# Stacked sample product in retention, moved SSD steps, an early odd norm and a row scale read from a PSUM bank

## What was changed

- Retention: the four 32-row products of `sample_out` become one product over 96 rows. Its operand `sps` holds the sample scores repeated four times along the columns, as high parts in two blocks of rows (two copies on ScalarE) and the rest in the third (one subtraction on GpSimd); the other operand is `vst`, which `updates` reads already.
- SSD: the 8 masked copies `bm` are made in three steps instead of all in step 0; `decayed` is moved later in group 0 and, for five states of group 1, ahead of `sx(1)`; of group 1's state updates, 3 to 7 move into the output tiles. TensorE finishes one output tile before the others.
- Odd norm: the product `norm(2)` stands after five of eight steps of the first two tiles, and ScalarE and VectorE take its result before they split further chunks.
- Last retention head: the gates, the inverse and the normalisation stand earlier, and the output's second half is ordered by tile.
- End: ScalarE writes the row scale first into the bank for VectorE, then into `rstd` for GpSimd; VectorE scales six tiles instead of five, and there are four stores instead of five.

```diff
-OWN_LAST = (5, 6, 7)
+BM_STEPS = {1: (0, 1), 2: (2, 3, 4), 3: (5, 6, 7)}
+OWN_LAST = (6, 7)
+        sps = nc.alloc_sbuf_tensor_at("sps", [P, 4, NS], F32R, offset=at_sst)
...
             sp.wait_ge(y_pool, 2)
-            sp.dma_start(y_out[:, 5:7, :], hF[:, 5:7, :]).then_inc(y_stored, 16)
-            sp.wait_ge(y_ready, 5)
-            sp.dma_start(y_out[:, 4:5, :], hF[:, 4:5, :]).then_inc(y_stored, 16)
-            sp.wait_ge(y_pool, 3)
-            sp.dma_start(y_out[:, 7:8, :], hF[:, 7:8, :]).then_inc(y_stored, 16)
-            sp.wait_ge(y_stored, 16 * 5)
+            sp.dma_start(y_out[:, 6:8, :], hF[:, 6:8, :]).then_inc(y_stored, 16)
+            sp.wait_ge(y_ready, 6)
+            sp.dma_start(y_out[:, 4:6, :], hF[:, 4:6, :]).then_inc(y_stored, 16)
+            sp.wait_ge(y_stored, 16 * 4)
...
         TensorE, even_out:
-            tiles([t, t + 1], y_even, (ylo_ready, 0), CHUNK + 4, 2 * CHUNK)
+            tiles([t, t + 1], y_even, (ylo_ready, 0), CHUNK + 4, CHUNK + 6)
+            tiles([t], y_even, (ylo_ready, 0), CHUNK + 6, 2 * CHUNK)
+            for i in range(1, 2):
+                tiles([t + i], y_even, None, CHUNK + 6, 2 * CHUNK)
...
         TensorE, retention and odd_out:
             def sample_out(h):
-                for quad in QUAD:
-                    last = mm(out[quad, 0:w], Sp[0:NS, hg % 2, TP + P:BLK], rvA[0:NS, h, 2, :], start=True, stop=True)
+                pe.wait_ge(vst_ready, hg + 1)
+                pe.wait_ge(sps_ready, h + 1)
+                last = mm(out[:, 0:w], sps[STACK].rearrange("p a t -> p (a t)"), vst[STACK, 0:CV], start=True, stop=True)
...
-            tiles([O, O + 1], operand_of(2), (xlo_ready, 2 * KD))
+            tiles([O, O + 1], operand_of(2), (xlo_ready, 2 * KD), 0, 5)
             norm(2)
+            tiles([O, O + 1], operand_of(2), (xlo_ready, 2 * KD), 5, KD)
...
             updates(CH - 1, LATE_STATES)
+            t, own = START["odd_out"], 2 * CH - 2
+            tiles([t], y_odd, (ylo_ready, 16), CHUNK, own)
             back("r", CH - 1, AH + CH - 1)
-            out_rest("odd_out", y_odd, (ylo_ready, 16))
+            for i in (1, 2):
+                tiles([t + i], y_odd, None, CHUNK, own)
+            tiles([t], y_odd, (ylo_ready, 16), own, 2 * CHUNK)
...
         ScalarE:
+                if n == 4:
+                    s.do(act(mb("norm4")[:, 0:T], rstd[:], ACT.Exp, scale=-0.5), rstd_ready)
                 s.do(act(rstd[:], rstd[:], ACT.Exp, scale=-0.5), rstd_ready)
...
+            def samples_high(h, hg):
+                wait_empty(eng, f"rsc{h}")
+                for row in (ROW[0], ROW[2]):
+                    s.do(act(sps[row], bc(Sp[0:NS, hg % 2, TP + P:BLK], 1, 4), ACT.Copy), sps_hi)
...
-            split(last_chunk(O + 1) + 3)
             norm(2)
+            split(last_chunk(O + 1) + 3)
-            norm(2)
...
                 product(f"ro0{h}", num[:, hg % 2, 0, 0:CV])
                 if h > 1:
                     back("r", h - 2, y_odd)
+                if h + 1 == CH:
+                    for i in range(2 * h - 1, 2 * h + 2):
+                        gate(i)
+                    log_and_exp()
...
         VectorE, SSD:
-                    decayed(0, range(3, 5))
                 if i == SI0 + 3:
-                    decayed(0, range(5, NB))
+                    decayed(0, range(3, 6))
+                if i == PAIRS - 1:
+                    decayed(0, range(6, NB))
...
             si(1)
+            decayed(1, range(5))
             sx(1)
...
-            decayed(1, range(3))
             for b_ in range(3):
                 su(1, b_)
             group_norm(1)
-            decayed(1, range(3, NB))
-            for b_ in range(3, NB):
-                su(1, b_)
-            out_tiles("even_out", 1)
+            decayed(1, range(5, NB))
+            def last_states(i):
+                for b_ in {0: range(3, 6), 1: range(6, NB)}.get(i, ()):
+                    su(1, b_)
+            out_tiles("even_out", 1, last_states)
...
         VectorE, the end:
-                do(tt(hF[:, i, :], xT[:, i, :], rstd[:], ALU.mult), y_ready)
+                do(tt(hF[:, i, :], xT[:, i, :], mb("norm4")[:, 0:T], ALU.mult), y_ready)
...
         GpSimd:
+            def samples_low(h, hg):
+                eng.wait_ge(sps_hi, 2 * h + 2)
+                do(tt(sps[ROW[1]], bc(Sp[0:NS, hg % 2, TP + P:BLK], 1, 4), sps[ROW[0]].bitcast(F32), ALU.subtract), sps_ready)
```

More of the change, by code:

```diff
@@ L565, in build @@
         vst_hi, vst_ready = sem("vst_hi"), sem("vst_ready")
+        sps_hi, sps_ready = sem("sps_hi"), sem("sps_ready")
         xt_ready, xst_hi, bst_hi = sem("xt_ready"), sem("xst_hi"), sem("bst_hi")
@@ L1235, in _ @@
             updates(CH - 1, LATE_STATES)
+            t, own = START["odd_out"], 2 * CH - 2
+            tiles([t], y_odd, (ylo_ready, 16), CHUNK, own)
             back("r", CH - 1, AH + CH - 1)
-            out_rest("odd_out", y_odd, (ylo_ready, 16))
+            for i in (1, 2):
+                tiles([t + i], y_odd, None, CHUNK, own)
+            tiles([t], y_odd, (ylo_ready, 16), own, 2 * CHUNK)
+            for i in (1, 2):
+                tiles([t + i], y_odd, None, own, 2 * CHUNK)
+            tiles([t + 3], y_odd, None, CHUNK, 2 * CHUNK)
+            for half in range(2):
+                out_part("odd_out", half, range(4, KD), y_odd)
             ffn(1)
@@ L1551, in _ @@
                     back("a", AH - 1, y_even)
[L1552 to L1555, removed]
+                if i in BM_STEPS:
+                    if i == 1:
+                        for j in range(2):
+                            eng.wait_ge(pout_out[j], 16 * (AH // 2))
+                        eng.wait_ge(blo_ready, BG)
+                    for b in BM_STEPS[i]:
                         s.do(act(bm[STACK, b], bst[STACK].bitcast(F32), ACT.Copy, scale=mine[STACK, b:b + 1]), bm_ready)
@@ L1601, in _ @@
             O = START["odd"]
+            norm(2)
             split(last_chunk(O + 1) + 3)
-            norm(2)
             log_and_exp()
@@ L1625, in _ @@
                 step(h, 0)
-                for i in ((2 * h - 1, 2 * h) if h else (0,)):
-                    gate(i)
-                log_and_exp()
+                if h + 1 < CH:
+                    for i in ((2 * h - 1, 2 * h) if h else (0,)):
+                        gate(i)
+                    log_and_exp()
                 if h and h + 2 <= CH:
@@ L1643, in _ @@
                     s.do(act(vst[row, 0:CV], rvA[0:NS, h, 2, :], ACT.Copy), vst_hi)
+                samples_high(h, hg)
+                if h + 1 == CH:
+                    inverse(hg - 1)
                 step(h, 3)
-                if h:
+                if h and h + 1 < CH:
                     inverse(hg - 1)
@@ L1648, in _ @@
                     keys("r", h + 1, hg + 1)
-            gate(15)
-            log_and_exp()
             split(R_OUT + 3 + 3)
@@ L1683, in low, with out_tiles @@
                        op0=ALU.mult, op1=ALU.subtract), xlo_ready)
-            def out_tiles(phase, n):
+            def out_tiles(phase, n, behind=None):
                 for i in range(KD):
@@ L1694, in out_tiles @@
                     eng.sem_inc(x_ready, 1)
+                    if behind is not None:
+                        behind(i)
                     if i:
@@ L2109, in _ @@
                     do(tt(xws[ROW[2], :], xt[0:NS, :], xws[ROW[0], :].bitcast(F32), ALU.subtract), xws_ready)
-                    decayed(0, range(3, 5))
                 if i == SI0 + 3:
-                    decayed(0, range(5, NB))
+                    decayed(0, range(3, 6))
+                if i == PAIRS - 1:
+                    decayed(0, range(6, NB))
+                    settle()
                 if i == PAIRS - 1:
@@ L2224, in _ @@
                     statistics("r", h - 1, hg - 1)
+                if h + 1 == CH:
+                    normalise("r", h - 1, hg - 1)
                 step(h, 3)
@@ L2228, in _ @@
                     front("r", h + 1, hg + 1)
-                if h:
-                    normalise("r", h - 1, hg - 1)
+                    if h:
+                        normalise("r", h - 1, hg - 1)
+            back("r", CH - 2)
             split(R_OUT + 3 + 3)
-            back("r", CH - 2)
             sample_out(CH - 1)
@@ L2324, in heads @@
                     do(tt(vst[ROW[2], 0:w], values(h), vst[ROW[0], 0:w].bitcast(F32), ALU.subtract), vst_ready)
+                    settle()
+                    samples_low(h, hg)
                     settle()
@@ L2456, in _ @@
             eng.wait_ge(xg_ready, KD)
-            eng.wait_ge(rstd_ready, 5)
+            eng.wait_ge(rstd_ready, 6)
             for i in OWN_LAST:
```

## The program it belongs to

```python
# SSD, per chunk (layer 0)
y = einsum('bgels,bsgep->blgep', M, xc) + einsum('blgn,bgepn->blgep', cc, S) * exp(acum)[..., None]
S_new = S * exp(a_last)[..., None, None] + einsum('bsgep,bsgn->bgepn', xc * w[..., None], bc)
yg = (y + D_skip * xs) * silu(z); yb = yg * rsqrt(mean(yg * yg) + EPS) * b_norm_g
# retention, per head (layer 1)
s = einsum('blhd,bshd->bhls', qc, kc) * intra
o = einsum('bhls,bshv->blhv', s, vc) + einsum('blhd,bhdv->blhv', qc, S) * cross
S_new = S * chunk_decay + einsum('bshd,bshv->bhdv', kc * into, vc)
y = head_norm(o, norm_g) * silu(g)
# end
y = rmsnorm(x, norm_final_g)
```

## The kernel as it stood

| what | us |
|---|---|
| median of 3 runs (lowest to highest) | 1007.3 (1007.22 to 1008.68) |
| the profiled execution | 1007.24 |
| its span in the trace | 1005.1 |
| TensorE (PE) busy | 978.2 |
| VectorE (DVE) busy | 751.2 |
| ScalarE (ACT) busy | 571.7 |
| GpSimd (POOL) busy | 359.6 |

### One profiled run, no edit

How to read it: one execution, slowest core, us unless ns; L and a number is a source line. 1 busy time by engine, 2 the same in 40 slices (tenths; PEclk the granted TensorE clock), 3 DMA queues, 4 the chain that set the end, 5 groups by cost and what they waited for, 6 DMA issues and landing times.

```text
span 1005.1 us, 19190 instructions
## 1 busy us (share of the span) xinstructions
PE 978.2 (97%) x7240; PEld 932.0 (93%) x7240; DVE 751.2 (75%) x1353; ACT 571.7 (57%) x968; POOL 359.6 (36%) x580
## 2 busy tenths in 40 slices
PE   8999999999899999999999999999999999999996
PEld 7998888777799999999999989998989999999995
DVE  6886889887968999974468757777665799998543
ACT  7637667875446666563443456666555666665431
POOL 3112232200025777760026512222321477777101
PEclk9999999999999999999999999999999999999998
DMA  8563555356464544455447547667645445544631
GB/s 301 187 237 127 185 178 155 117 193 200 169 231 153 169 168 162 165 170 183 163 141 247 194 151 225 188 198 219 210 131 185 152 168 169 167 161 156 198 133 48
DMA packets 65260, 177.22 MB, mean 176 GB/s; under 512 B 6080, under 2 KB 24512, under 8 KB 65168
## 3 DMA queue, kind: packets, MB, share of 16 engines
q1 hardware_dynamic: 64880, 174.86, 52.4%
q0 software_dynamic: 288, 1.12, 0.3%
HBM read 154.92 MB, written 21.05 MB: 175 GB/s over the span
## 4 chain that ended last, share of the span: by engine, by line
PE 84%; DVE 9%; ACT 4%; issue 2%; DMA 1%; SPq 0%; POOL 0%; DVEq 0%; ACTq 0%; POOLq 0%
PE bank L818 25%; PE bank L820 24%; PE bank L819 24%; DVE wl L1675 2%; PE bank L874 2%; ACT wh L1255 1%; DVE st L1965 1%; PE bank L1193 1%; DVE cy L1802 1%; PE bank L1161 1%; DMA raw<-wts 1%; DVE sts L2058 1%; ACT L1268 1%; PE bank L1167 1%; PE bank L886 0%
## 5 line engine op out<-in xcount | busy, mean ns | idle before, releaser
L1255 ACT ACTIVATE wh<-raw 128x1024 fp32r<-128x1024 f32 x257 | 271.4, 1058 | 312.2 <-PE bank L820 299.6
L1675 DVE TENSOR_TENSOR wl<-raw,wh 128x1024 fp32r<-128x1024 f32 x257 | 315.3, 1228 | 146.7 <-ACT wh L1255 145.8
L818 PE MATMUL bank<-hH,wh 128*128 128x288 f32 x1160 | 351.1, 303 | 2.7 <-DVE wl L1675 1.2
L819 PE MATMUL bank<-hL,wh 128*128 128x288 f32 x1160 | 343.4, 296 | 0.0
L820 PE MATMUL bank<-hH,wl 128*128 128x288 f32 x1160 | 342.5, 295 | 0.0
L818 PEld LDWEIGHTS bank<-hH,wh 128*128 128x128 f32 x1160 | 218.7, 189 | 6.5 <-DVE wl L1675 1.4
L819 PEld LDWEIGHTS bank<-hL,wh 128*128 128x128 f32 x1160 | 218.9, 189 | 0.7
L820 PEld LDWEIGHTS bank<-hH,wl 128*128 128x128 f32 x1160 | 219.2, 189 | 0.0
L1802 DVE SCALAR_TENSOR_TENSOR cy<-pad,vec,cy 128x304 f32<-128x304 f32 (+1 forms) x212 | 144.0, 680 | 4.5 <-ACT cy L1305 0.6
L2280 POOL COPY pad<-fst 128x16 f32<-128x16 f32 x88 | 94.3, 1076 | 67.7 <-DVE cy L1802 67.7
L820 PE MATMUL bank<-HH,wl 128*128 128x288 f32 x352 | 104.5, 297 | 0.0
(11 more groups left out here) (339 smaller groups left out, 1590.2 us busy)
## 6 DMA issues: line engine op xcount, KB each, us to landing
raw<-wts SPq DMA_DIRECT2D x257, 512.0 KB, 3.3
st<-r_in SPq DMA_DIRECT2D x9, 512.0 KB, 7.1
r_out<-st SPq DMA_DIRECT2D x9, 512.0 KB, 4.5
st<-c_in SPq DMA_DIRECT2D x8, 514.0 KB, 6.5
c_out<-st SPq DMA_DIRECT2D x8, 514.0 KB, 5.1
sts<-h_in SPq DMA_DIRECT2D x12, 256.0 KB, 5.2
h_out<-sts SPq DMA_DIRECT2D x12, 256.0 KB, 2.2
st3r<-r_in SPq DMA_DIRECT2D x4, 512.0 KB, 6.3
```

The costliest lines, as they stand in the source:

```text
L818: mm(out, h, xh, start=(k == 0), stop=False)
L819: mm(out, h, xl, start=False, stop=False)
L1255: s.do(act(wh[:, c % RING, :], raw[:, c % RING, :], ACT.Copy), hi_ready)
L1675: do(tt(wl[:, c % RING, :], raw[:, c % RING, :], wh[:, c % RING, :].bitcast(F32), ALU.subtract), lo_ready)
```

## Forecast, written ahead of the run

The prediction took TensorE to set the time, busy for 978.2 of 1005.1 us. Its terms, 3.1 + 3.5 + 1 + 3.5 + 0.7 = 11.8 us, gave 995.5 us, range 990 to 1001.5 us.

## Timing with the edit

Change in run time: -1.9%.

The kernel took 987.9 us (median of four runs, 987.05 to 988.84) against 1007.3 us, a ratio of 0.981 with a 95% interval of 0.980 to 0.982. The execution of the changed kernel that was traced is the slowest of its four (988.84 us), so the traces show 18.4 us of the gain.

The account below looks back on a forecast made before the run.

Parts of the forecast that it names:

- sample product, eight heads: Retention heads: one product over 96 rows replaces eight small passes, saving 0.4 us a head, 3.1 us over eight heads.
- stall for one weight chunk behind SSD, clock included: TensorE's 4.0 us wait for a wl chunk, 256 to 273 us: about 3.5 us back, plus 1 us of clock.
- smaller places (SSD pairs, last retention head): Idle and slow clock at 212 to 240 us, earlier wait for E, last head's wait for yF: 3.5 us together.
- early norm, end: The early norm and the kernel's end with its four stores: perhaps 0.7 us gained together.
- the rival that they come late and stall every head: Retention: late stacked scores cost 24 us over eight heads, ending at 1019 us; chance 0.04 of slower by over 0.2%.

## Review

### Why the prediction was too cautious

**The main cause of the gain** is that TensorE, which sets the time, has three things less to pay for. Its idle time fell by 8.7 us (26.9 to 18.2 us). The retention sample product and what follows it fell by 0.63 us a head, 5.0 us in all. And three of the four stretches of about 4 us at a granted clock of 0.54 to 0.64, which followed the waits that the change is aimed at, are gone (a fifth, near 134 us, is the same in both kernels), so that less time is lost to the lower clock: 6.6 us before (length times one less the clock: 3.70 us at 0.54, 4.10 at 0.59, 4.0 at 0.62, 4.60 at 0.64) against 1.7 us after (4.20 us at 0.59). Sample product and clock make 9.9 us, close to the 9.7 us by which its busy time fell; with the idle time that is the 18.4 us by which the span shrank. The forecast named these parts and had the sign; its sum was 6.6 us short of the trace. Term by term:

| term of the forecast | forecast, us | in the traces, us |
|---|---|---|
| sample product, eight heads | 3.1 | 5.0 |
| stall for one weight chunk behind SSD, clock included | 4.5 | 0.45 |
| smaller places (SSD pairs, last retention head) | 3.5 | about 10 |
| early norm, end | 0.7 | 2.2 |

So its misses were larger than their sum: the stall's term was 4 us too high and hid as much of what the others lacked. That the total came no further off is luck.

**The step that failed** is "From all these smaller places I count 3.5 us." For the pairs of heads of SSD and the last retention head it had named 5.7 us (1.0 us of idle, 1.7 us of slow clock, and waits of 1.2 and 1.8 us) and took 3.5 us of them, without a row or a reason for the discount. It also gave no price to two slow stretches: the one behind the 1.2 us wait, which it did not mention, and the one behind the 1.8 us wait, which it only named. Each cost 1.7 us (3.70 us at 0.54, 4.60 us at 0.64). Measured, the SSD pairs went from 46.0 to 40.0 us for the same 309 products: 2.65 us were idle, and 3.35 us were the clock, which rose from 0.93 to 1.00. With the last head's gates and output order changed alone, the kernel took 1002.3 instead of 1007.0 us, 4.6 us; the trace before had 2.3 us of idle there and 1.7 us of slow clock behind it. These waits came from the order of ScalarE's and VectorE's work; the change put that work where neither holds TensorE up.

**The sample product was mis-sized**, at 3.1 us against 5.0 us. The forecast took a fourth of the 0.67 us in which four state updates followed the small products as the price of a 96-row product, 0.17 us; it measured 0.12 us. And it left the followers as they were, although in the trace before the other four updates of the same head, with no small products ahead of them, took 0.47 us. With the stacked product alone a head took 19.99 instead of 20.62 us. The extra copies on ScalarE and GpSimd cost nothing that the trace shows, as forecast; the rival that they come late and stall every head did not happen.

**The stall for the weight chunk was right in its place, and almost none of its gain came.** The forecast expected 3.5 us of TensorE's 4.0 us wait back, and 1 us of clock, because state scalings and updates of VectorE no longer stand ahead of that chunk. With those moves alone the stretch from the last SSD pair to the norm product became 2.9 us shorter (71.1 to 68.2 us), with no slow clock behind the wait that was left. In the whole change it became 0.45 us shorter (71.10 to 70.65 us): a wait of 2.0 us and 4.2 us at a clock of 0.59 remain. Part of this is that the faster group 0 brings TensorE there earlier; with the group 0 moves alone the stretch grew to 73.1 us. The reason is a new one: ScalarE and VectorE sat idle there for over 4 us each, because the sync queue issued the next weight chunk only behind the last state stores. With two chunks issued ahead of them in the changed kernel the stretch became 3.6 us shorter again (67.0 us), the wait went and the clock stayed at 1.00. About 2 us of that are the wait; the rest is the drop of the clock behind it, which another run with the same code and the same wait did not have (69.1 us).

**The end gained more than forecast.** With VectorE's last scalings reading the row scale from SBUF again, its six scalings took 3.50 instead of 2.27 us beside GpSimd, and by that about 1.1 of the 1.87 us come from the bank. The early norm was not run alone; its part is read from one wait.

**Whether the parts need each other is not shown.** The four main parts made alone (sample product, group 0 and group 1 of SSD, last retention head) give 3.6, 3.2, 2.9 and 4.6 us by their medians, 14.3 us. The early norm and the end add 2.2 us by the traces (the wait for Sp fell from 0.59 to 0.22 us, the end by 1.87 us). That is 16.5 us, and together they gave 19.4 us. But each of the four numbers has an interval of 1.2 to 1.6 us either way, so 2.9 us is about the noise of their sum, and by the spans of the traces the four give 3.9, 3.3, 4.7 and 4.7 us, with the 2.2 us 18.8 against 18.4 us together.

The traces do show what single parts lost to code that they leave as it was. The sample product alone had a wait of 2.4 instead of 1.8 us at the last head. The moves in group 0 of SSD alone gave 2 of their 6 us back in front of the unchanged group 1, 0.7 us of it as idle time and the rest as slower products. Besides, the clock differed in unchanged code: at the last head the slow stretch cost over 1 us more than before in three of the four runs, and the run with the group 1 moves alone had no slow stretch at two places where the kernel before had one. Why it did stays open.

### What to carry to other kernels

Price a short wait of TensorE together with the slow stretch that the clock column shows behind it: here waits of 1.0 to 2.0 us often had about 1.7 us more behind them, though not in every run. When a product is replaced, compare its followers with the same operations elsewhere in the trace. After an engine has been brought forward, look at what the transfer queue issues in its program order: a stored result that waits for an engine holds up the weights behind it.

### What was not expected of the hardware

The same short waits did not always bring the clock down. Behind 1.0 us of idle near 223 us the clock was 0.59 for 4.1 us in the kernel before, and 1.00 in the run with the moves in group 1 of SSD alone, whose code up to there is the same. Behind 1.6 us near 130 us, in code that no run changes, it fell for about 4 us in the kernels before and after, and stayed at 1.00 in that run. Behind 2.0 us near 275 us it was 0.59 in the changed kernel, and 1.00 where only the last scalings read another operand. Levels between 0.50 and 1.00 are means of 1.2 and 2.4 GHz over the window.

Small 32-row products slow what follows them: four state updates took 0.67 us behind them, 0.47 us in the same head without them, and 0.47 us once the small products were replaced.
